# Second-branch gates ahead of the differential attention's q, k, v pieces in a hybrid encoder's dense order

## The chip, the cores and the metric

One core of a Trainium2 chip. The metric is the device time in microseconds of one execution of the whole program; the time of a kernel is the median of its runs.

## The reference

Two sequences of 256 and 512 tokens (768 in all, width 1024) go through two layers with the same weights, all in float32. A layer is a token mixer and a SwiGLU. The mixer computes

```
h = rms_norm(x) ; proj = h @ w_in
A: q, k normed per head, rotary; three dilated sliding windows (6 heads of 64); merge by softmax denominators
B: u = silu(conv(b_c)); q, k = u @ b_wq, u @ b_wk; mLSTM forward and backward (4 heads of 128); norm; * sigmoid(b_o)
C: q, k normed per head, rotary; differential attention (4 heads); norm
gates = sigmoid(gate_pre)            # three branches x 1024 channels
x = x + (sum_b gates_b * (o_b @ w_branch_b)) @ w_out
x = x + (silu(hg) * hu) @ w_ffn_out  # [hg, hu] = rms_norm(x) @ w_ffn_in
```

## The kernel before, in words

Every product of activations and weights is made of three matmuls, from a high and a low part of each operand (lines 1931 to 1933 in `product`; line 2012 in the SwiGLU's loop). The weights come in sub-chunks of 128 x 1024 through three buffers (`wraw`): SP loads one (line 862), ScalarE copies it to the high part (`split`, line 1209), VectorE subtracts for the low part (line 1517). Four sub-chunks are a chunk; two chunks are held at a time. `split_plan` spreads the four splits of chunk c over the dense steps of chunk c - 1.

The work of a layer is one list, STEPS, made by `schedule` (line 360), and every engine walks it in this order: TensorE, ScalarE, VectorE and POOL each do their own part of a step when they come to it, so each engine's queue is in the order of the list. There are two kinds of steps.

- **Dense steps**, in the hand-written list `dense`: a `piece` (one 128-token tile times 384 or 512 columns, 24 matmuls), a `bc` or `gate` step (128 columns of a weight times half of all tokens, 24 matmuls of 384 columns), `bg`, `turn` (transposes), `branch` and `wout`. Their outputs rotate through three PSUM banks, so a dense step waits for the evacuation of the one three before it. Output is staged in three slots (`stage`), stored to DRAM by POOL (line 929), and read again later.
- **Side steps**, in `side_order`: attention A, the mLSTM of B, attention C. They go between the dense steps. A side step has a gap: `schedule` puts it after so much dense work, counted by `dense_cost` (3.9 for a gate, 5.2 for a piece of 512 columns) since the last side step with a gap; half-done steps are rounded with ROUND = 0.45.

The evacuations of the dense steps that the change touches differ. A gate: ScalarE makes a sigmoid of three activations (lines 1218 to 1220); VectorE does nothing. A c piece of q or k: ScalarE squares from PSUM (line 1262), VectorE sums per head (line 1551), ScalarE makes the reciprocal root (lines 1213 and 1214), VectorE scales, multiplies the gain and rotates (lines 1558 to 1570). A c piece of v: one copy on ScalarE (line 1272). There are 16 gate steps a branch (8 of 128 columns, two halves of the tokens) and 18 c pieces (q, k, v of 6 tiles).

The mLSTM side steps. First the gate scans on VectorE: `b_scan` 0 and 1 beside the merges of A, `b_scan` 2 ahead of `b_early` and `b_conv` 0, and `b_scan` 3 after the next dense step. (`b_early` has POOL load conv_in, line 1062; `b_conv` is three VectorE operations, the last at line 1722, and a sigmoid on ScalarE.) `b_columns` (TensorE, line 2093) transposes the scans' results and waits for all four (line 1705 is a scan's last operation). Then come 8 units, one for each head of each sequence: units 0 to 3 are the heads of the short sequence (two tiles), 4 to 7 of the long one (four tiles). A unit u is

- `b_qk` (TensorE, line 2107): waits for the silu (line 1729) and for `b_h`, VectorE's result of the unit before (line 1778); ScalarE copies it out of PSUM
- `b_norm` u - 1 (VectorE, lines 1785 to 1790), `b_decay` (VectorE adds masks, line 1743; ScalarE's exponentials, lines 1364 to 1368), `b_conv` u + 1
- `b_score` (TensorE, line 2116): VectorE multiplies scores and decays (lines 1754, 1755); ScalarE makes the output gate's sigmoid; then `b_silu` u + 1
- `b_out` (TensorE, line 2131): waits for those products; VectorE divides (lines 1768 to 1778) and sets `b_h`; ScalarE squares (line 1377)

The gap ahead of `b_qk` is 8 for units 1 to 3 and 4 otherwise, ahead of `b_score` 4, ahead of `b_out` 8.

The dense order now is: A's pieces, bc, bg, bvo, the gates of branch 0, the c pieces, the gates of branches 1 and 2, then the branches. So `b_scan` 3 and units 0 to 2 lie beside the c pieces, units 3 to 6 beside the gates of branch 1, and unit 7 beside those of branch 2.

Of the kernel before, what the change touches and what calls it, by code (L numbers as in the profile page):

```python
# [27 lines left out]
KD = D // P  # L28
# [39 lines left out]
def chunk_list():  # L68

    chunks = []  # L70
    for g in range(A_G):
        for part in A_PART:
            col = part * A_G * A_W + g * A_W
            w = A_W + BG_W if len(chunks) == C_BG else A_W
            chunks.append(("a", [("in", 2 * j, 2, col, w) for j in range(4)]))
    chunks.append(("bc", [("in", 0, 8, COL_B + h * P, P) for h in range(B_H)]))
    for i in (1, 2):
        chunks.append(("bvo", [("in", 2 * j, 2, COL_B + i * B_W, B_W) for j in range(4)]))
    gates = [("gate", [("in", 0, 8, COL_GATE + (4 * i + j) * P, P) for j in range(4)]) for i in range(6)]
    chunks += gates[0:2]  # L80
    for i in range(3):
        chunks.append(("c", [("in", 2 * j, 2, COL_C + i * C_W, C_W) for j in range(4)]))
    chunks += gates[2:6]
    for b in range(3):
        chunks.append(("branch", [("branch", *MIX_ROWS[b], 2 * j * P, 2 * P) for j in range(4)]))
    for h in range(2):
        chunks.append(("out", [("wout", 2 * j, 2, h * 512, 512) for j in range(4)]))
    return chunks


CHUNKS = chunk_list()
FIRST_SUB = [sum(len(s) for _, s in CHUNKS[:c]) for c in range(len(CHUNKS) + 1)]
C_BC, C_BVO, C_C, C_BRANCH, C_OUT = 9, 10, 14, 21, 24
C_GATE = (12, 13, 17, 18, 19, 20)
BG_SUBS = range(FIRST_SUB[C_BG], FIRST_SUB[C_BG + 1])
FFN_SUB0 = FIRST_SUB[-1]
ALL_SUBS = FFN_SUB0 + 6 * GROUPS
# [9 lines left out]
def chunk_of(s):  # L107
# [6 lines left out]
    if kind == "gate":  # L114
        return C_GATE[(8 * s[1] + s[2]) // 4], s[2] % 4
    if kind == "branch":
# [186 lines left out]
def side_order():  # L303

    order = list(A_ORDER) + [(("m_load",), 3), (("a_merge", 0), 9)]
    beside = [[], [("b_rows",)], [], [("b_gates",)], [("b_soft",), ("b_scan", 0)], [("b_scan", 1)]]
    for t in range(NT):
        order += [(("a_merge", t + 1), 0)] if t + 1 < NT else []
        order += [(x, 0) for x in beside[t]]
        order.append((("turn", 0, t), 6 if t else 10))  # L310
    order += b_order() + [(("turn_load", 1, 0), 0), (("turn_load", 1, 1), 0)] + c_order()
    order.insert(3, (("c_lam_load",), 0))
    order.insert([x for x, _ in order].index(("a_turn", 2)), (("c_lambda",), 0))
    return order


def dense_cost(s):

    if s[0] == "piece":
        return 3.9 if s[1] < 9 else 5.2  # L320
    if s[0] == "turn":
        return 0.8
    if s[0] == "bg":
        return 0.4
    if s[0] == "turn_load":
        return 0
    if s[0] == "branch":
        return 0.5 * MIX_ROWS[s[1]][1]
    return 3.9


def side_needs(s):

    kind = s[0]
    if kind == "a_load":
        g = PREPS[s[1]][0]
        if g == 0:
            t = last_tile(s[1])
            return ("piece", 2, t + 1) if t + 1 < NT else ("piece", 3, 0)
        return ("piece", 6, 1) if g == 1 else ("bc", 1, 1)  # L340
    if kind == "b_rows":
        return ("bg", 1)
    if kind == "c_fold":
        return ("piece", C_C + 2, NT - 1)
    if kind == "c_norm" and s[1] >= 4:
        return ("c_flip", s[1] - 4)
    return None
# [12 lines left out]
def schedule():  # L360
    steps = [("piece", 0, 0), ("first", 4), ("norm", 2), ("rms", 4), ("piece", 0, 1), ("first", 5), ("norm", 3), ("rms", 5),
             ("piece", 0, 2), ("first", 6), ("norm", 4), ("piece", 0, 3), ("first", 7), ("norm", 5), ("piece", 0, 4),
             ("piece", 0, 5)]
    steps += [("piece", 1, t) for t in range(NT)]
    dense = [("piece", 2, t) for t in range(NT)] + [("piece", c, t) for c in range(3, 9) for t in range(NT)]
    dense += [("bc", h, q) for h in range(B_H) for q in range(2)] + [("bg", q) for q in range(2)]
    dense += [("piece", c, t) for c in range(C_BVO, C_BVO + 2) for t in range(NT)]
    dense += [("gate", 0, d, q) for d in range(KD) for q in range(2)]
    dense += [("piece", c, t) for c in range(C_C, C_C + 3) for t in range(NT)]
    dense += [("gate", b, d, q) for b in (1, 2) for d in range(KD) for q in range(2)]  # L370
    for d in range(KD):
        dense += [("branch", 0, d, q) for q in range(2)]
        if d < NT:
            dense.append(("turn", 1, d))
        if d + 2 < NT:
            dense.append(("turn_load", 1, d + 2))
    dense += [("branch", 1, d, q) for d in range(KD) for q in range(2)]
    dense += [("branch", 2, d, q) for q in (1, 0) for d in range(KD)]
    side, gone, since = side_order(), set(), 0
    flips, normed, flipped, folded, spent = list(range(len(C_HEADS))), {}, 0, 0, 0  # L380
    while dense or side or flips:
        if flips and flips[0] in normed and ("gate", 2, KD - 1, 1) in gone and (
                spent >= max(normed[flips[0]] + 8, flipped + 3, folded + 3) or not dense or not side and dense[0] == ("branch", 2, 0, 0)):
            steps.append(("c_flip", flips.pop(0)))
            gone.add(steps[-1])
            flipped = spent
            continue
        ready = bool(side) and (side_needs(side[0][0]) is None or side_needs(side[0][0]) in gone)
        d = dense[0] if dense else None
        blocked = d is None or (d[0] == "branch" and (  # L390
            ("turn", d[1], NT - 1) if d[1] < 2 else ("c_flip", 3 if d[3] else 7)) not in gone) or (
            d[0] == "turn" and ("b_out", len(B_UNITS) - 1) not in gone)
        if ready and (blocked or since + ROUND * dense_cost(d) * (side[0][1] > 0) >= side[0][1]):
            step, gap = side.pop(0)
            if gap:
                since = 0
        else:
            assert not blocked, side[0]
            step = dense.pop(0)
            since += dense_cost(step)  # L400
            spent += dense_cost(step)
        steps.append(step)
        gone.add(step)
        if step[0] == "c_fold":
            folded = spent
        if step[0] == "c_scale":
            normed[step[1]] = spent
    done = 0
    for i, (t, h) in enumerate(WOUT):
        steps.append(("wout", t, h))  # L410
        if (t, h) == (2, 0):
            steps.append(("ffn_split",))
        if done < NT and i >= WOUT.index((FFN_TILES[done], 1)):
            steps.append(("rms", NT + done))
            if done:
                steps.append(("norm", NT + done - 1))
            done += 1
    steps += [("rms", NT + t) for t in range(done, NT)] + [("norm", 2 * NT - 1)]
    return steps


STEPS = schedule()
FIRST_STEPS = [("rms", 0), ("first", 0), ("first", 1), ("rms", 1), ("first", 2), ("first", 3), ("norm", 0), ("rms", 2),
               ("norm", 1), ("rms", 3)]
# [1857 lines left out]
```

## Time and profile before

| what | us |
|---|---|
| runs: median (lowest, highest) | 3198.19 (3196.94, 3200.71) |
| the profiled execution | 3194.62 |
| its span in the trace | 3192.8 |
| one mLSTM unit beside c pieces, units 1 and 2 of layer 0 (from one b_out to the next) | 30.41 |
| one mLSTM unit beside gates, units 5 and 6 of layer 0 | 26.29 |

The span is the part of the profiled execution between its first and last instruction. All times of the trace count from the span's start; layer 0 runs from 0 to some 1580 us, layer 1 behind it with the same steps. Line numbers are those of the kernel before. PE is TensorE, DVE VectorE, ACT ScalarE, POOL GpSimd, SP the queue of weight loads. A matmul's recorded duration is longer than the distance between two of them, because they are pipelined; the length of a step is read from start to start.

### The profile page before, as it was taken

How to read it: one execution, taken by the hardware profiler on the slowest of the kernel's cores; microseconds unless marked ns; L12 is line 12 of the kernel's file. 1: busy time of each engine (PE TensorE's matmuls, PEld its weight loads, DVE VectorE, ACT ScalarE, POOL GpSimd, SP SyncE). 2: the span in 40 equal slices, each digit the busy share in tenths (PEclk: the TensorE clock that was granted, in tenths of full speed). 3: DMA queues.
4: the chain of work that ended last, by engine and by line, in shares of the span. 5: the costliest groups of instructions: out<-in, count | busy, mean ns of one | idle time of the engine just before them, and what ended most of it. 6: DMA issues, size and time to landing. Idle time of an engine off the chain costs nothing.

```text
span 3192.8 us, 45229 instructions
## 1 busy us (share of the span) xinstructions
PE 3121.2 (98%) x17568; PEld 2879.7 (90%) x17568; DVE 1540.5 (48%) x3147; ACT 1184.1 (37%) x2666; POOL 509.8 (16%) x879
## 2 busy tenths in 40 slices
PE   7999999999999999999999999999999999999999
PEld 7999998898888999999999998988887989999998
DVE  4545237654565343443564452475545643443434
ACT  4334444466542221111233444444755422111211
POOL 1111322122251000000012124212223500000000
PEclk9999999999999999999999999999999999999999
DMA  5334444444484221211233344434334831212212
GB/s 193 116 119 122 141 135 147 135 130 121 133 204 137 66 79 40 79 59 59 77 129 124 95 145 140 144 123 143 119 113 149 214 121 49 80 59 59 79 39 73
DMA packets 273466, 358.49 MB, mean 112 GB/s; under 512 B 27536, under 2 KB 210000, under 8 KB 273288
## 3 DMA queue, kind: packets, MB, share of 16 engines
q1 hardware_dynamic: 213736, 179.41, 19.1%
q0 software_dynamic: 59552, 176.68, 17.8%
q8 instruction: 115, 1.88, 0.2%
q14 instruction: 63, 0.52, 0.1%
HBM read 264.42 MB, written 91.59 MB: 112 GB/s over the span
## 4 chain that ended last, share of the span: by engine, by line
PE 85%; DVE 5%; ACT 4%; issue 3%; DMA 2%; POOL 1%; SPq 0%; ACTq 0%; POOLq 0%; DVEq 0%
PE ps L2012 21%; PE ps L1931 18%; PE ps L1933 18%; PE ps L1932 18%; PE ps L2083 2%; PE ps L2131 1%; PE ps L2068 1%; PE ps L2057 1%; PE ps L2157 1%; PE ps L2116 1%; PE ps L2045 1%; ACT arena L1314 1%; DVE c_s L1811 1%; PE ps L2179 1%; DVE wl L1517 1%
## 5 line engine op out<-in xcount | busy, mean ns | idle before, releaser
L1931 PE MATMUL ps<-wh,xh 128*128 128x384 f32 (+2 forms) x1440 | 532.0, 369 | 4.9 <-DVE stage L1596 2.9
L1933 PE MATMUL ps<-wh,xl 128*128 128x384 f32 (+2 forms) x1440 | 518.1, 360 | 0.0
L1932 PE MATMUL ps<-wl,xh 128*128 128x384 f32 (+2 forms) x1440 | 517.4, 359 | 0.0
L1931 PE MATMUL ps<-xh,wh 128*128 128x384 f32 x1280 | 445.8, 348 | 11.4 <-DVE stage L1596 3.8
L1517 DVE TENSOR_TENSOR wl<-wraw,wh 128x1024 fp32r<-128x1024 f32 (+2 forms) x208 | 232.6, 1120 | 463.4 <-ACT wh L1209 463.3
L1933 PE MATMUL ps<-xh,wl 128*128 128x384 f32 x1280 | 430.3, 336 | 0.0
L1932 PE MATMUL ps<-xl,wh 128*128 128x384 f32 x1280 | 429.9, 336 | 0.0
L2012 PE MATMUL ps<-xl,wh 128*128 128x384 f32 x1280 | 325.4, 335 | 0.0
L2012 PE MATMUL ps<-xh,wl 128*128 128x384 f32 x1280 | 325.3, 335 | 0.0
L2012 PE MATMUL ps<-xh,wh 128*128 128x384 f32 x1280 | 325.1, 335 | 0.0
L1881 DVE SCALAR_TENSOR_TENSOR arena<-arena,ps 128x768 f32<-128x768 f32 x44 | 42.0, 954 | 546.0 <-ACT arena L1466 546.0
L1931 PEld LDWEIGHTS ps<-wh,xh 128*128 128x128 f32 x1440 | 272.7, 189 | 32.1 <-DVE stage L1596 3.6
L1933 PEld LDWEIGHTS ps<-wh,xl 128*128 128x128 f32 x1440 | 272.2, 189 | 23.7
L1932 PEld LDWEIGHTS ps<-wl,xh 128*128 128x128 f32 x1440 | 273.0, 190 | 21.7
L1931 PEld LDWEIGHTS ps<-xh,wh 128*128 128x128 f32 x1280 | 241.9, 189 | 20.1 <-issue 8.1
L1932 PEld LDWEIGHTS ps<-xl,wh 128*128 128x128 f32 x1280 | 242.0, 189 | 4.0 <-issue 3.8
L1466 ACT ACTIVATE arena<-ps 128x768 f32<-128x768 f32 x44 | 35.8, 814 | 560.0 <-PE ps L2012 534.3
L1933 PE MATMUL ps<-wh,ol 128*128 128x512 f32 x624 | 243.5, 390 | 0.0
L1932 PE MATMUL ps<-wl,oh 128*128 128x512 f32 x624 | 243.4, 390 | 0.0
L1931 PE MATMUL ps<-wh,oh 128*128 128x512 f32 x624 | 243.1, 390 | 0.0
L1933 PEld LDWEIGHTS ps<-xh,wl 128*128 128x128 f32 x1280 | 241.3, 189 | 0.0
L929 POOL DMA_DIRECT2D qkv_a<-stage x108 | 59.0, 547 | 1119.8 <-ACT stage L1272 798.8
(233 smaller groups left out, 5194.9 us busy)
## 6 DMA issues: line engine op xcount, KB each, us to landing
wraw<-in_w_in SPq DMA_DIRECT2D x96, 512.0 KB, 3.8
wraw<-in_w_ffn_in SPq DMA_DIRECT2D x88, 512.0 KB, 4.0
wraw<-in_w_in SPq DMA_DIRECT2D x72, 384.0 KB, 3.3
wraw<-in_w_ffn_out SPq DMA_DIRECT2D x44, 512.0 KB, 3.9
qkv_a<-stage POOLq DMA_DIRECT2D x108, 192.0 KB, 2.2
gate_t<-stage POOLq DMA_DIRECT2D x96, 192.0 KB, 2.2
stage<-gate_t POOLq DMA_DIRECT2D x78, 192.0 KB, 3.9
mix_t<-stage POOLq DMA_DIRECT2D x52, 192.0 KB, 3.6
```

Of the source, the lines that this page charges most:

```text
L929: pool.dma_start(dst, src).then_inc(stored[m % SLOTS], 16)
L1314: ins = act.activation(pr, pr, ACT.Exp, bias=a_o[:, i, A_W + h:A_W + h + 1], scale=-1.0, accum_out=a_o[:, i, A_W + A_H + h:A_W + A_H + h + 1])
L1466: act.activation(f_e[:, ft, :].rearrange("p (h n) -> p h n", h=2), ps[:, bank:bank + 2, 0:HALF_TOK], ACT.Tanh, scale=0.5).then_inc(f_ex, 1)
L1517: dve.tensor_tensor(wl[:, half, j, 0:w], wraw[:, n % RAW, 0:w], wh[:, half, j, 0:w].bitcast(F32), ALU.subtract).then_inc(w_lo, 1)
L1811: dve.tensor_reduce(c_s[:, u % 4, 0:2], side[:, 0:1024].rearrange("p (m n) -> p m n", m=2)[:, :, 0:n * P], AX_X, ALU.max, negate=True).the ...
L1881: fch.link(dve.scalar_tensor_tensor(e2, e2, 1.0, ps[:, bank:bank + 2, 0:HALF_TOK], ALU.add, ALU.mult))
L1931: pe.matmul(out, ah, bh, start=first, stop=False)
L1932: pe.matmul(out, ah, bl, start=False, stop=False)
L1933: return pe.matmul(out, al, bh, start=False, stop=last)
L2012: mm = pe.matmul(pair[0:cols, q, 0:HALF_TOK], w[:, half, j, sl_], v[:, k, q * HALF_TOK:(q + 1) * HALF_TOK], start=(k == 0 and w is wh and ...
L2045: mm = pe.transpose(side[:, A_FOLD + i * P:A_FOLD + (i + 1) * P], a_in[:, r, i // 3, (i % 3) * P:(i % 3 + 1) * P], ident[:, :])
L2083: mm = pe.matmul(side[:, o:o + HD], a_pt[:, u % 2, at:at + P], a_in[:, p % 3, 2, h * HD:(h + 1) * HD], start=(i == 0), stop=(i == nk - 1))
```

## The change

In the list of weight chunks the two chunks of the second branch's gates (branch 1) go ahead of the three c chunks, and the chunk numbers follow: the c pieces are chunks 16 to 18 (14 to 16 before), the gates of branch 1 are chunks 14 and 15 (17 and 18 before). In the dense order the 16 gate steps of branch 1 come directly after those of branch 0, and the 18 c pieces behind them. The side list, its gaps and the planner are as before.

```diff
--- before.py
+++ after.py
@@ -77,10 +77,10 @@
     for i in (1, 2):
         chunks.append(("bvo", [("in", 2 * j, 2, COL_B + i * B_W, B_W) for j in range(4)]))
     gates = [("gate", [("in", 0, 8, COL_GATE + (4 * i + j) * P, P) for j in range(4)]) for i in range(6)]
-    chunks += gates[0:2]
+    chunks += gates[0:4]
     for i in range(3):
         chunks.append(("c", [("in", 2 * j, 2, COL_C + i * C_W, C_W) for j in range(4)]))
-    chunks += gates[2:6]
+    chunks += gates[4:6]
     for b in range(3):
         chunks.append(("branch", [("branch", *MIX_ROWS[b], 2 * j * P, 2 * P) for j in range(4)]))
     for h in range(2):
@@ -90,8 +90,8 @@
 
 CHUNKS = chunk_list()
 FIRST_SUB = [sum(len(s) for _, s in CHUNKS[:c]) for c in range(len(CHUNKS) + 1)]
-C_BC, C_BVO, C_C, C_BRANCH, C_OUT = 9, 10, 14, 21, 24
-C_GATE = (12, 13, 17, 18, 19, 20)
+C_BC, C_BVO, C_C, C_BRANCH, C_OUT = 9, 10, 16, 21, 24
+C_GATE = (12, 13, 14, 15, 19, 20)
 BG_SUBS = range(FIRST_SUB[C_BG], FIRST_SUB[C_BG + 1])
 FFN_SUB0 = FIRST_SUB[-1]
 ALL_SUBS = FFN_SUB0 + 6 * GROUPS
@@ -365,9 +365,9 @@
     dense = [("piece", 2, t) for t in range(NT)] + [("piece", c, t) for c in range(3, 9) for t in range(NT)]
     dense += [("bc", h, q) for h in range(B_H) for q in range(2)] + [("bg", q) for q in range(2)]
     dense += [("piece", c, t) for c in range(C_BVO, C_BVO + 2) for t in range(NT)]
-    dense += [("gate", 0, d, q) for d in range(KD) for q in range(2)]
+    dense += [("gate", b, d, q) for b in range(2) for d in range(KD) for q in range(2)]
     dense += [("piece", c, t) for c in range(C_C, C_C + 3) for t in range(NT)]
-    dense += [("gate", b, d, q) for b in (1, 2) for d in range(KD) for q in range(2)]
+    dense += [("gate", 2, d, q) for d in range(KD) for q in range(2)]
     for d in range(KD):
         dense += [("branch", 0, d, q) for q in range(2)]
         if d < NT:
```

## Rows read from the trace of the kernel before

**Rows 1.** The page, busy time of each engine: us, share, instructions.

```profile
PE 3121.2 (98%) x17568; PEld 2879.7 (90%) x17568; DVE 1540.5 (48%) x3147; ACT 1184.1 (37%) x2666; POOL 509.8 (16%) x879
```

**Rows 2.** Busy time by stretch, both layers; the first line names the columns.

```profile
core 0: us, PE busy (x) PEld busy (x) DVE busy (x) ACT busy (x) POOL busy (x), PEclk, DMA share, GB/s
...
540.25:549.12 8.87, 8.87 (x49) 7.56 (x50) 7.08 (x16) 2.65 (x8) 2.11 (x4) 0.81 0.30 91
567.26:597.67 30.41, 30.41 (x143) 25.41 (x142) 23.19 (x61) 13.44 (x36) 6.17 (x10) 1.00 0.34 106
...
676.43:702.72 26.29, 26.29 (x151) 23.43 (x150) 14.84 (x34) 17.63 (x45) 5.74 (x9) 1.00 0.41 123
...
2121.15:2131.57 10.42, 10.42 (x49) 8.76 (x50) 7.07 (x16) 2.65 (x8) 3.63 (x6) 0.67 0.33 94
```

**Rows 3.** The chain that ended last, layer 0: start us, us, what.

```profile
523.39 4.38 DMA arena<-conv_in
...
530.58 0.59 ACT stage L1262
...
535.95 1.13 DVE arena L1701
...
676.43 4.47 PE ps L2131 x40
```

**Rows 4.** Timeline of TensorE: start, us, line, operation, tiles, [idle before, releaser].

```profile
520.95 0.48 PE L1931 MATMUL ps<-wh,xh 128*128 128x512 f32 x1
...
540.25 1.83 PE L2093 MATMUL ps<-ident,arena 4*128 4x4 f32 x24 [2.69 <-DVE arena L1705]
...
2121.15 2.18 PE L2093 MATMUL ps<-ident,arena 4*128 4x4 f32 x24 [3.32 <-DVE arena L1705]
```

**Rows 5.** Timeline of ScalarE, layer 0: two gates' sigmoids and a split.

```profile
516.80 0.49 ACT L1218 ACTIVATE stage<-ps 128x384 f32<-128x384 f32 x1 [1.76 <-PE ps L1933]
...
520.96 0.49 ACT L1218 ACTIVATE stage<-ps 128x384 f32<-128x384 f32 x1 [1.61 <-PE ps L1933]
...
522.47 0.47 ACT L1294 ACTIVATE oh<-ps 128x384 fp32r<-128x384 f32 x1
...
532.36 1.04 ACT L1209 ACTIVATE wh<-wraw 128x1024 fp32r<-128x1024 f32 x1
```

**Rows 6.** Timeline of VectorE, layer 0: a c piece's head norms, a split.

```profile
531.19 0.69 DVE L1551 TENSOR_REDUCE head_s<-stage 128x8 f32<-128x512 f32 x1 [1.87 <-ACT stage L1262]
...
534.73 1.22 DVE L1517 TENSOR_TENSOR wl<-wraw,wh 128x1024 fp32r<-128x1024 f32 x1
```

**Rows 7.** Timelines of TensorE and VectorE, layer 0: end of unit 1.

```profile
597.51 1.50 PE L2131 MATMUL ps<-arena 128*128 128x129 f32 x12
...
607.24 0.43 DVE L1778 TENSOR_TENSOR arena<-arena 128x256 f32<-128x256 f32 x1
...
609.77 1.02 PE L2107 MATMUL ps<-arena 128*128 128x256 f32 x4
```

**Rows 8.** Timelines of VectorE, ScalarE, layer 0: unit 4's b_out to unit 5's score.

```profile
680.94 0.17 DVE L1768 COPY unit_s<-ps 128x8 f32<-128x8 f32 x1 [1.59 <-PE ps L2131]
...
683.11 0.69 DVE L1778 TENSOR_TENSOR arena<-arena 128x512 f32<-128x512 f32 x1
...
685.59 0.47 ACT L1218 ACTIVATE stage<-ps 128x384 f32<-128x384 f32 x1
...
689.30 0.69 DVE L1785 TENSOR_TENSOR arena<-arena,unit_s 128x512 f32<-128x512 f32 x1
...
693.09 0.40 ACT L1364 ACTIVATE arena<-arena 128x128 f32<-128x128 f32 x1 [3.99 <-DVE arena L1743]
...
698.04 0.69 DVE L1754 TENSOR_TENSOR arena<-ps,arena 128x512 f32<-128x512 f32 x1 [2.63 <-ACT arena L1368]
...
699.70 0.47 ACT L1218 ACTIVATE stage<-ps 128x384 f32<-128x384 f32 x1
...
701.23 0.68 DVE L1729 TENSOR_TENSOR arena<-arena 128x512 f32<-128x512 f32 x1
```

## Prediction

> **What bounds the kernel now.** I read the page's table of engines first: TensorE is busy 98% of the span, VectorE 48%, ScalarE 37% [rows 1]. So the end is set by TensorE's in-order queue, and a reordering can only add or remove gaps in it; the matmuls themselves stay the same. Then I read busy time by stretch, over the part of layer 0 that the change reorders [rows 2]. With c pieces beside a two-tile unit of the mLSTM, VectorE is busy 23.19 of 30.41 us; with gates beside a four-tile unit 14.84 of 26.29 us. TensorE has no gap in either stretch. So two heavy things, the pieces' head norms and the four-tile units, are now kept apart. The one gap of TensorE in the part that the change reaches first is at the transposes of line 2093, which wait 2.69 us for VectorE's last scan in layer 0 and 3.32 us in layer 1 [rows 4]. After each the granted clock falls to its lower level (1.2 GHz) for a while: its mean is 0.81 over 8.87 us in layer 0 and 0.67 over 10.42 us in layer 1 [rows 2], so 8.87 x 0.19 = 1.7 us and 10.42 x 0.33 = 3.4 us of work at full clock are lost. The chain of waits says why the scan is late: the load of conv_in lands at 527.8, then come the convolution, ScalarE's sigmoid, the square of the first c piece at 530.58, and scan 3 starts only at 535.95 [rows 3].
>
> **The side order stays.** The planner's costs are 3.9 for a gate and 5.2 for a c piece. A side step with gap 4 comes after one dense step by either cost, one with gap 5 after one, one with gap 8 after two (3.9 + 0.45 x 3.9 is under 8, as is 5.2 + 0.45 x 5.2). So every side step keeps its place counted in dense steps, but a gate lasts 4.16 us on TensorE (from one gate's first activation to the next, [rows 5]) and a c piece 5.5 us (three of them from 520.95 to the beginning of the wait, 540.25 - 2.69 = 537.56, [rows 4]). In all, 16 gates change places with 18 pieces; their matmuls, DMAs (a weight load for every sub-chunk, a store for every step) and copies keep their count. SP's loads keep their order by number and stand against the same steps, and POOL's stores keep their place in its queue; a gate's store can wait behind the load of nmx as a piece's does today, with three stage slots in between, so I cost both at nothing. If that cover failed, ScalarE would wait for a stage slot, and TensorE, two banks further on, for ScalarE.
>
> **Term A, the scans.** Removed from VectorE ahead of scan 3: one piece's norms, 3.54 us from reduce to end [rows 6]. Added on ScalarE: a gate's sigmoid, 1.51 us [rows 5], before it may split the next weights, and VectorE's own split stands behind that split and ahead of the scan. So from 530.58: 1.5 (sigmoid) + 1.0 (ScalarE's split, [rows 5]) + 1.15 (VectorE's split, [rows 6]) = 534.2, and a scan of 4.3 us (535.95 to 540.25) ends at 538.5, 1.7 us sooner than now. TensorE meanwhile has three gates in place of three pieces and arrives at 520.95 + 3 x 4.16 + 0.1 = 533.5, 4.0 us sooner. The gap grows by 2.3 us, to 5.0. The clock loses again after it; as the gap only gets longer, I leave the loss at 1.7 and 3.4 us (bounds per layer: 0 more, or layer 1's 3.4 in both).
>
> **Term B, the first unit after the swap.** The c pieces with head norms (q and k, 12 of the 18) now lie beside unit 3 and the four-tile units 4 and 5. In unit 3 the steps from b_qk to b_out are those of unit 1 today: piece, b_score, piece, piece, b_out. Today VectorE is behind there: TensorE begins b_out at 597.51, and VectorE is through with its result only at 607.24 + 0.43 = 607.67, 10.2 us later [rows 7]. That costs nothing today, because two pieces stand between b_out and the next b_qk at 609.77 [rows 7]. In the new order only one does (the gap before b_qk is 4 from unit 4 on, 8 before). TensorE would be at b_qk 4 at 609.77 - 5.5 = 604.3, and 607.67 is 3.4 us later; the next unit's convolution of four tiles, also ahead in the queue, adds some tenths. I take 3.6 us.
>
> **Terms C to E, units 4 and 5.** The template is the four-tile unit between b_out 4 and b_out 5 today [rows 8], where the gates cost VectorE nothing; I put pieces into it, and count from the moment when VectorE's b_out result is ready (683.8 there).
> - VectorE and ScalarE, unit 4: squares and rstd 1.2 (1.8 for four tiles, 683.8 to 685.59; unit 3 has two), the piece's square 0.6 [rows 3], its norms 3.54, a split 1.15, norm and decay masks 3.0 (3.8 for four tiles, 689.30 to 693.09, less half of a norm), ScalarE's decays and the convolution's sigmoid 6.6 (693.09 to 699.70), then, behind them on ScalarE, the next piece's square 0.6, norms 3.54, split 1.15, score 3.2 (698.04 to 701.23): 24.6 us until b_out 4 may start.
> - TensorE in that time: b_qk and b_score with their edges 5.2 (26.29 [rows 2] - 4 x 4.16 for four gates - 4.4 for b_out [rows 3]), and three pieces of 5.45: 21.5 us. **C** is a wait of 3.1 us.
> - Then VectorE has silu 0.65, two pieces' norms 7.1, a split 1.15 and the b_out operations 2.85 (680.94 to 683.8), in all 11.75 us, while TensorE has b_out 4.4 and one piece 5.5. **D** is 1.85 us at b_qk 5.
> - Unit 5 again, four tiles before it, one split fewer: 1.8 + 0.6 + 3.54 + 1.15 + 3.8 + 6.6 + 0.6 + 3.54 + 3.2 = 24.85 against 21.5: **E** is 3.35 us, at b_out 5.
> From there the pieces are v, a plain copy without norms, so units 6 and 7 run as today. The clock also falls after such waits; what it loses between C and E is hidden, because VectorE and ScalarE set the pace there. After E it shows: 1.7 us, as after the like gap of layer 0 (bounds 0 and 3.4).
>
> **The sum.** Per layer 2.3 + 3.6 + 3.1 + 1.85 + 3.35 + 1.7 = 15.9 us; two layers 32 us. The profiled execution took 3194.62 us (span 3192.8), the median of the runs shown is 3198.19; 3194.6 + 32 = 3226.6 for the one, 3230 for the other, which I give.
>
> **A rule against this sum.** [Rows 2] show that by stretches the kernel has unlike loads. The Trainium skill, Perfetto Trace Analysis, section Optimization Strategy, says that a kernel whose most loaded engine changes over time may gain by interleaving such stretches. Light gates beside the scans would be such an interleaving, and by it the gap at line 2093 and its clock loss go. The trace agrees for the scans alone; for the units the change does the opposite.
>
> **The rivals.**
> 1. Faster: the scans gain. The place is scan 3; it decides whether it ends sooner by more than TensorE arrives sooner. If the gap closed, 2.69 + 1.7 + 3.32 + 3.4 = 11 us would go: 3187 us. For it: a piece's norms leave VectorE ahead of the scan. Against: 1.7 us sooner against 4.0. Chance 0.07. The rule of the Trainium skill above is this rival.
> 2. Slack takes up B to E: the pieces do not fall behind, as the state of the queues at the swap is better than today's unit 1 (the gates before leave VectorE idle). Then only A is left, 2 x 2.3 = 4.6: 3203 us, within the bound of no change. For it: VectorE is 76% busy in [rows 2], not 100%. Against: ScalarE and VectorE wait for each other in order, so the chain counts and not the share. Chance 0.13, with 0.02 in it for a planner that shifts the side steps after all.
> 3. B is real, but the chain of C to E is shorter by the 3 us that separate it from TensorE's time: 2 x (2.3 + 3.6) = 12: 3210 us. Chance 0.2.
> 4. Every wait also draws layer 1's clock loss into the open: 2 x (14.2 + 3.4 after E + 6 after B, C and D together) = 47: 3245 us. Chance 0.1.
> The forecast has 0.5.
>
> **The numbers.** The likeliest case gives 3230 us. The range of 8 in 10 leaves out rivals 1 and 2 and takes in 3 and 4: 3206 to 3246. About 0.2%, 6.4 us, is what a measurement of this kernel can tell from no change. Faster by more: 0.07; within it: 0.14; slower by more: 0.79.
>
> **What would show it.** In the new profile TensorE's wait at line 2093 is about 5 us for VectorE's scan, later waits of 3 to 4 us stand at line 2107 (b_qk 4, for the b_out result), twice at line 2131 (b_out 4 and 5, for VectorE's products) and a shorter one at 2107 (b_qk 5). VectorE is busy some 23 us of a unit there. If line 2093 shows no wait, A is wrong; if 2107 and 2131 show none, B to E are, and the kernel is as fast as before. If units 0 to 2 beside the gates show waits, I missed a load on ScalarE.

## The result, and the profile after

| kernel | median (lowest to highest), us | runs | ratio to before [95% interval] |
|---|---|---|---|
| before | 3197.57 (3190.68 to 3200.71) | 4 | |
| after | 3228.74 (3225.09 to 3232.55) | 4 | 1.0102 [1.0088, 1.0116] |

The change makes the kernel 31 us slower. The two profiled executions took 3194.62 and 3228.67 us (spans 3192.8 and 3226.6): 34.05 us more, which is what the rows below have to add up to. The kernel before has one run more here than in the table ahead of the prediction. Line numbers are the same in both kernels.

First the page of the kernel after, busy time of each engine.

```profile
PE 3134.6 (97%) x17568; PEld 2888.2 (90%) x17568; DVE 1540.3 (48%) x3147; ACT 1185.5 (37%) x2666; POOL 509.7 (16%) x879
```

Against [rows 1] the counts are equal and VectorE, ScalarE and POOL work as long as before. TensorE is busy 13 us longer with the same instructions: that is matmuls at the lower clock. The rest, some 20 us, is gaps. TensorE's waits in layer 0 from 440 to 850 us say where (engine, line, releaser; total, times, longest):

```profile
PE ps L2107 <- DVE arena L1778: 5.2, 2, 3.8
PE ps L2093 <- DVE arena L1705: 5.0, 1, 5.0
PE ps L2131 <- DVE arena L1755: 3.2, 2, 3.1
```

The first and third have no counterpart before in this stretch, and the second was 2.69 [rows 4]. TensorE's timeline puts each at its step; the first six rows are layer 0 (`b_columns`, then `b_out` 3, `b_qk` 4, `b_out` 4, `b_qk` 5, `b_out` 5), the last three `b_columns`, `b_qk` 4 and `b_out` 5 in layer 1:

```profile
537.96 2.72 PE L2093 MATMUL ps<-ident,arena 4*128 4x4 f32 x24 [5.01 <-DVE arena L1705]
...
639.93 1.60 PE L2131 MATMUL ps<-arena 128*128 128x129 f32 x12
...
650.77 3.75 PE L2107 MATMUL ps<-arena 128*128 128x512 f32 x4 [3.77 <-DVE arena L1778]
...
675.33 4.73 PE L2131 MATMUL ps<-arena 128*128 128x129 f32 x40 [0.17 <-DVE arena L1755]
...
687.02 1.95 PE L2107 MATMUL ps<-arena 128*128 128x512 f32 x4 [1.48 <-DVE arena L1778]
...
711.85 7.51 PE L2131 MATMUL ps<-arena 128*128 128x129 f32 x40 [3.06 <-DVE arena L1755]
...
2138.57 2.72 PE L2093 MATMUL ps<-ident,arena 4*128 4x4 f32 x24 [5.13 <-DVE arena L1705]
...
2251.50 3.75 PE L2107 MATMUL ps<-arena 128*128 128x512 f32 x4 [3.77 <-DVE arena L1778]
...
2312.58 7.57 PE L2131 MATMUL ps<-arena 128*128 128x129 f32 x40 [3.07 <-DVE arena L1755]
```

Each wait over 3 us is followed by the lower clock level (1.2 GHz). Busy time by stretch, columns as in [rows 2]: from `b_columns` on, from `b_qk` 4, from `b_qk` 5, `b_out` 5 itself, and from `b_out` 4 to `b_out` 5; then, in layer 1, from `b_columns` on, from `b_qk` 4 on, and `b_out` 5.

```profile
537.96:546.23 8.27, 8.27 (x48) 8.25 (x49) 2.27 (x7) 0.31 (x2) 4.05 (x6) 0.66 0.61 175
...
650.77:660.67 9.90, 9.90 (x28) 6.67 (x29) 7.39 (x22) 4.58 (x14) 2.38 (x4) 0.72 0.30 94
...
687.02:694.31 7.29, 7.29 (x29) 5.34 (x30) 4.32 (x9) 4.59 (x16) 0.54 (x1) 1.00 0.04 11
...
711.85:719.12 7.27, 7.27 (x40) 7.27 (x41) 2.81 (x3) 0.00 (x0) 0.00 (x0) 0.60 0.64 180
...
675.33:711.85 36.52, 31.98 (x148) 24.61 (x148) 25.99 (x63) 19.44 (x49) 6.83 (x11) 0.99 0.36 109
...
2138.57:2146.95 8.38, 8.38 (x48) 8.36 (x49) 2.39 (x9) 0.31 (x2) 4.04 (x6) 0.65 0.60 180
...
2251.50:2261.50 10.00, 10.00 (x29) 6.76 (x30) 7.46 (x23) 4.69 (x14) 2.48 (x4) 0.72 0.30 95
...
2312.58:2320.00 7.42, 7.42 (x41) 7.42 (x42) 2.82 (x3) 0.00 (x0) 0.00 (x0) 0.60 0.62 177
```

A stretch's length times one minus its mean clock is the work lost: 8.27 x 0.34 = 2.8 us behind line 2093 (1.7 in [rows 2]), 9.90 x 0.28 = 2.8 behind `b_qk` 4, 7.27 x 0.40 = 2.9 in `b_out` 5. Behind the wait of 1.48 us the clock stayed at its upper level. From `b_out` 4 to `b_out` 5 VectorE is busy 25.99 us, against 14.84 between the same two steps in [rows 2], and TensorE 31.98 of 36.52. (The steps are numbered from 0: what the table ahead of the prediction calls units 1 and 2, and 5 and 6, runs from `b_out` 0 to 1 and from `b_out` 4 to 5.)

What keeps VectorE at `b_qk` 4 is seen in its own timeline (after; `b_out` 3 is on TensorE from 639.93 on). Between the silu (line 1729) and the division (from line 1768) stand the norms of the two q pieces ahead of `b_out` 3, and a split:

```profile
639.79 0.68 DVE L1729 TENSOR_TENSOR arena<-arena 128x512 f32<-128x512 f32 x1
640.39 0.67 DVE L1551 TENSOR_REDUCE head_s<-stage 128x8 f32<-128x512 f32 x1
...
643.93 1.22 DVE L1517 TENSOR_TENSOR wl<-wraw,wh 128x1024 fp32r<-128x1024 f32 x1
645.07 0.68 DVE L1551 TENSOR_REDUCE head_s<-stage 128x8 f32<-128x512 f32 x1
...
648.61 0.15 DVE L1768 COPY unit_s<-ps 128x4 f32<-128x4 f32 x1
...
650.20 0.42 DVE L1778 TENSOR_TENSOR arena<-arena 128x256 f32<-128x256 f32 x1
```

In the kernel before VectorE has at the same place, beside gates, an idle time of 4.45 us and the split:

```profile
649.28 0.69 DVE L1729 TENSOR_TENSOR arena<-arena 128x512 f32<-128x512 f32 x1 [0.96 <-ACT arena L1220]
654.42 1.23 DVE L1517 TENSOR_TENSOR wl<-wraw,wh 128x1024 fp32r<-128x1024 f32 x1 [4.45 <-ACT wh L1209]
```

After the change TensorE would begin `b_qk` 4 at 650.77 - 3.77 = 647.0, and VectorE's division begins only at 648.61.

### The profile page after: what moved, and what is told of

Read it like the earlier page. It is cut to its first block, busy times and chain, and to the rows that moved or that the text cites. A ratio compares the mean times of both kernels' runs of the same rounds, so it can differ in the third digit from the quotient of the medians.

```text
span 3226.6 us, 45229 instructions
## 1 busy us (share of the span) xinstructions
PE 3134.6 (97%) x17568; PEld 2888.2 (90%) x17568; DVE 1540.3 (48%) x3147; ACT 1185.5 (37%) x2666; POOL 509.7 (16%) x879
## 4 chain that ended last, share of the span: by engine, by line
PE 79%; DVE 9%; ACT 5%; issue 3%; DMA 1%; POOL 1%; SPq 0%; ACTq 0%; POOLq 0%; DVEq 0%
PE ps L2012 21%; PE ps L1931 16%; PE ps L1933 16%; PE ps L1932 16%; PE ps L2083 2%; DVE wl L1517 1%; PE ps L2131 1%; PE ps L2068 1%; PE ps L2057 1%; PE ps L2157 1%; ACT arena L1314 1%; PE ps L2045 1%; DVE stage L1561 1%; DVE stage L1558 1%; DVE head_s L1551 1%
## 5 line engine op out<-in xcount | busy, mean ns | idle before, releaser
L1932 PEld LDWEIGHTS ps<-wl,xh 128*128 128x128 f32 x1440 | 272.3, 189 | 24.6 <-issue 3.4
```

Source lines behind the costliest of these rows:

```text
L1932: pe.matmul(out, ah, bl, start=False, stop=False)
```

## The experiments

The theory: VectorE, walking the list in order with a q or k piece's norms in it, sets the pace at units 3 to 5, and the shorter gates expose the last scan. Two places, each with a clock loss behind it. The norms are work of VectorE and ScalarE by turns; the experiments move or leave out both parts together, so they don't tell how much each of the two engines weighs. The kernels ran in three groups, each beside the kernel before: the first three experiments (before: 3197.34 us, 15 runs), the next four kernels (3194.94, 17 runs) and the last two (3194.61, 11 runs). Ratios are to these.

**Half the change.** Only the first 8 of the 16 gates go ahead of the pieces. The edit, as a difference from the changed kernel (the chunk numbers follow):

```diff
-    chunks += gates[0:4]
+    chunks += gates[0:3]
...
-    dense += [("gate", b, d, q) for b in range(2) for d in range(KD) for q in range(2)]
+    dense += [("gate", 0, d, q) for d in range(KD) for q in range(2)]
+    dense += [("gate", 1, d, q) for d in range(4) for q in range(2)]
     dense += [("piece", c, t) for c in range(C_C, C_C + 3) for t in range(NT)]
+    dense += [("gate", 1, d, q) for d in range(4, KD) for q in range(2)]
```

> Only the first 8 of the 16 gates go ahead of the c pieces. Then the scans still lie beside gates, but the pieces with head norms lie beside units 1 to 3 (two tiles) and the four-tile units see only v pieces and gates. Theory of two places (the scans at line 2093, and apart from them the head norms beside four-tile units): the wait at 2093 is 5.0 us in each layer as after the change, no wait of over 1 us at lines 2107 and 2131; the time is before + 2 x 2.3 + about 2 us of clock, some 3204 us. Rival of one place (the late scans set VectorE and ScalarE back, and the later waits are their echo): the later waits come again and the time is near 3229 us.

Measured 3206.51 us (3203.08 to 3209.98), ratio 1.0034 [1.0021, 1.0048]: two places. Its waits in layer 0 (lines are 2 higher in this kernel):

```profile
PE ps L2095 <- DVE arena L1707: 5.0, 1, 5.0
PE ps L2133 <- DVE arena L1757: 2.2, 2, 1.5
```

The first place is paid in full with half the gates. The second has shrunk to two waits, of 0.69 us at `b_out` 2 and 1.48 us at `b_out` 3; the text expected none over 1 us. The four-tile units, beside v pieces and gates, wait for nothing at these lines.

**The pieces without norms.** The changed kernel, where the q and k pieces of the differential attention are plain copies like those of v; their head norms and rotary turn are left out.

```diff
-HEADS = {s: i for i, s in enumerate([s for s in STAGED if s[0] == "piece" and (
-    A_PART[s[1] % 3] < 2 if s[1] < 9 else s[1] in (C_C, C_C + 1))])}
+HEADS = {s: i for i, s in enumerate([s for s in STAGED if s[0] == "piece" and s[1] < 9 and A_PART[s[1] % 3] < 2])}
```

(and the semaphores' counts in a layer)

> The changed kernel without the head norms and rotary of the 12 c pieces of q and k: these are copied out like v, so that part of the computation is left out. Theory of two places: the wait at 2093 stays at 5.0 us, those at 2107 and 2131 in units 4 and 5 go (each was 3.5 to 3.8 or 1.6 us), and with their loss of clock some 2 x 12 us: about 3204 us. Rival that the order of the stores or the three stage slots makes those waits: they stay, and the time is within 5 us of 3229. Rival of one place: they stay too.

Measured 3198.65 us (3195.90 to 3206.34), ratio 1.0005 [0.9996, 1.0015]. Of TensorE's waits in layer 0 one at the changed places is left (lines 1 lower):

```profile
PE ps L2092 <- DVE arena L1704: 5.1, 1, 5.1
```

So the units' waits are due to the norms, and not to the gates' order as such. The wait of the first place is as long as expected, 5.0 us in layer 1 too, and the time is below the 3204 us expected. Those two waits are some 4 us longer than before (2.69 and 3.32 [rows 4]); the interval, from 1 us less than before to 5 us more, holds that, so the total neither shows the first place nor speaks against it.

**The transposes later.** The changed kernel, with `b_columns` one dense step later; the first unit's `b_qk` then follows it directly, so that all later side steps keep their places.

```diff
-             (("b_nmx",), 4), (("b_columns",), 5)]
+             (("b_nmx",), 4), (("b_columns",), 9)]
...
-        order.append((("b_qk", u), 8 if 0 < u < 4 else GAP_B[0]))
+        order.append((("b_qk", u), 8 if 0 < u < 4 else GAP_B[0] if u else 0))
```

> The changed kernel with one more gate between scan 3 and the transposes of line 2093 (gap 9 for 5) and one less between those and b_qk 0, so that all later steps stand where they stood. Theory of two places: the wait at 2093 falls from 5.0 to about 0.9 us, its loss of clock (3.4 us of work a layer) mostly goes, b_qk 0 gets a wait of 0.5 to 1 us for ScalarE's copy, and the waits at 2107 and 2131 stay as they are: 3229 - 2 x 6.8 = 3215 us. Rival of one place: the later waits shrink with it and the time goes to 3200 us or under.

Measured 3219.31 us (3217.84 to 3221.22), ratio 1.0074 [1.0057, 1.0092]: some 9 us of 31 gone, the rest stays. Waits in layer 0, then three stretches, from `b_columns` on, from `b_qk` 4 on and `b_out` 5:

```profile
PE ps L2107 <- DVE arena L1778: 5.3, 2, 3.8
PE ps L2131 <- DVE arena L1755: 4.2, 2, 3.1
...
PE ps L2093 <- DVE arena L1705: 0.9, 1, 0.9
PE ps L2107 <- ACT arena L1335: 0.5, 1, 0.5
```

```profile
539.05:547.90 8.85, 8.36 (x53) 8.19 (x54) 2.05 (x6) 1.78 (x6) 4.62 (x7) 0.81 0.62 178
647.43:656.38 8.95, 8.95 (x29) 6.08 (x30) 6.50 (x18) 4.00 (x12) 1.43 (x3) 0.81 0.23 66
708.54:714.66 6.12, 6.12 (x40) 6.12 (x41) 2.81 (x3) 0.00 (x0) 0.00 (x0) 0.72 0.67 191
```

Three things were not expected. The clock loss behind the transposes does not mostly go: behind a wait of 0.9 us, the transposes and a wait of 0.5 us it is still 8.85 x 0.19 = 1.7 us. (The 3.4 us in the text above is read from a stretch that begins within the wait; behind the wait it was 2.8.) The clock loss behind `b_qk` 4 is here 8.95 x 0.19 = 1.7 us, not 2.8, and the wait of `b_out` 4 is longer by nearly that much: line 2131 waits 4.2 us in two, 3.1 of them at `b_out` 5, so 1.1 at `b_out` 4, not 0.17. What TensorE doesn't lose to the clock there, it waits. And in `b_out` 5, behind a wait as long as in the changed kernel, the loss is 6.12 x 0.28 = 1.7 us, not 2.9. Nothing takes that up, so about 1 us a layer of the gain is not the first place's.

**Only k without norms.** The changed kernel; q keeps its norms, k's are left out.

```diff
-    A_PART[s[1] % 3] < 2 if s[1] < 9 else s[1] in (C_C, C_C + 1))])}
+    A_PART[s[1] % 3] < 2 if s[1] < 9 else s[1] == C_C)])}
```

(and the counts, as above)

> The changed kernel, with only the k pieces of the differential attention written as plain copies: their head norms and rotary turn are left out, those of the q pieces are kept. Theory, each wait belongs to the head work just ahead of it: the wait of 3.8 us at the fifth unit's first product stays (it stands behind q's heads), those of 1.4 us and 3.1 us around the sixth unit go, and with them the loss of clock behind them (3.4 us a layer): about 8 us a layer less than the changed kernel, 3212 us. Rival, the waits of the sixth unit are the echo of the first one, a VectorE that is late once and stays late: they stay at 1 us or more each and the time is above 3220 us. Second rival, the one wait that stays grows because the next one no longer shares it: 4.5 us or more at the fifth unit.

Measured 3210.42 us (3209.10 to 3211.39), ratio 1.0048 [1.0033, 1.0063]. Waits in layer 0:

```profile
PE ps L2093 <- DVE arena L1705: 5.0, 1, 5.0
PE ps L2107 <- DVE arena L1778: 3.7, 1, 3.7
```

`b_qk` 4 waits as in the changed kernel; neither `b_out` 4 nor the sixth unit (`b_qk` 5 and `b_out` 5) waits at all. Those waits belong to k's norms and are no echo of a VectorE that was late once.

**v first.** The changed kernel with the c chunks in the order v, q, k; nothing is left out.

```diff
+C_PART = (2, 0, 1)
...
-    for i in range(3):
+    for i in C_PART:
```

(and `C_PART` where a chunk's part is looked up, and the two later chunks in the list of pieces with norms)

> The changed kernel with the three chunks of the differential attention in the order v, q, k in place of q, k, v: nothing is left out, the head work of q and k comes six dense steps later. Theory, the waits move with the head work: nothing or under 0.5 us at the fifth unit's first product (3.8 us in the changed kernel), waits of 1 to 4 us around the sixth unit as before, and new ones of 1 to 4 us around the seventh; 3222 to 3238 us. Rival, the fifth unit is tight by itself there, since its gaps of four dense steps follow gaps of eight: its wait stays at 3 us or more, with 3225 us or more.

Measured 3236.17 us (3230.63 to 3242.73), ratio 1.0124 [1.0108, 1.0141]. TensorE's timeline, layer 0 (lines 1 higher): `b_qk` 4, then `b_out` 4, `b_out` 5 and `b_out` 6.

```profile
648.56 1.88 PE L2108 MATMUL ps<-arena 128*128 128x512 f32 x4
672.37 6.37 PE L2132 MATMUL ps<-arena 128*128 128x129 f32 x40 [2.12 <-DVE arena L1756]
...
708.89 6.37 PE L2132 MATMUL ps<-arena 128*128 128x129 f32 x40 [3.07 <-DVE arena L1756]
...
746.56 6.37 PE L2132 MATMUL ps<-arena 128*128 128x129 f32 x40 [3.07 <-DVE arena L1756]
```

The wait at `b_qk` 4 is gone, and the rival that unit 4 is tight by itself with it. The waits went where the norms went, beside a third four-tile unit: one of 3.07 us at `b_out` 6 that the changed kernel doesn't have.

What the shorter gap ahead of `b_qk` from unit 4 on adds to the norms is not shown. With v pieces it makes no wait, as just seen; but the changed kernel with two pieces ahead of `b_qk` 4 and 5, as units 1 to 3 have them, has no time: in that order steps of attention C wait for each other without end.

**The kernel before, transposes later.** Two ways: the first edit of the third experiment alone, so that all later side steps come one dense step later, and both its edits. (The "merges" of the two texts are the transposes of `b_columns`, and their "four dense steps" are four units of the planner's gap, which is one dense step.)

> The kernel before with one edit: the two merges that wait for the last scan come four dense steps later, and all later side steps with them. Theory, that place is the one wait that both kernels pay and a longer cover takes it away: 2.7 us and 3.3 us of waiting and 1.7 us and 3.4 us of lost clock gone, about 11 us in all, 3187 us. Rival, the stages behind it come four dense steps later and give it back, since the last of them bound the layer: 3195 to 3203 us.

> The kernel before with the two merges four dense steps later and the first unit's product right behind them, so that all later side steps keep their places. Theory: 2.7 us and 3.3 us of waiting and 1.7 us and 3.4 us of lost clock gone, less a wait of some 0.5 us in each layer of the first unit's product for ScalarE: about 10 us less, 3188 us. Rival, the product now waits for the merges' copies by as much as was won: 3195 us or more.

The first: 3187.61 us (3184.79 to 3189.39), ratio 0.9976 [0.9967, 0.9986], 7 us less than before where 11 were expected. The second: 3203.19 us (3200.40 to 3207.47), ratio 1.0026 [1.0015, 1.0037]; the rival was right, and by more than it said. First `b_qk` 0 on TensorE in layer 0 of the first, then TensorE and ScalarE of the second:

```profile
552.49 0.89 PE L2107 MATMUL ps<-arena 128*128 128x256 f32 x3 [1.58 <-ACT arena L1335]
```

```profile
543.05 1.67 PE L2093 MATMUL ps<-ident,arena 4*128 4x4 f32 x24
551.11 2.04 PE L2107 MATMUL ps<-arena 128*128 128x256 f32 x4 [6.39 <-ACT arena L1335]
```

```profile
545.73 0.30 ACT L1213 ACTIVATE head_s<-head_s,eps 128x8 f32<-128x8 f32 x1 [2.71 <-DVE head_s L1551]
...
549.28 0.30 ACT L1213 ACTIVATE head_s<-head_s,eps 128x8 f32<-128x8 f32 x1 [2.52 <-DVE head_s L1551]
...
550.76 0.20 ACT L1335 ACTIVATE arena<-ps 128x48 f32<-128x48 f32 x1
```

The transposes wait for nothing, but ScalarE's reading of their result (a copy and an exponential, lines 1333 and 1335, 0.2 us each) stands in its queue behind the reciprocal roots of two more pieces, and each of these waits for VectorE's sums. One dense step between the transposes and the product leaves 1.58 us of that, no step 6.39 us. Beside gates, in the third experiment, the same edits left waits of 0.9 us at the transposes and 0.5 us at the product. So with the transposes one step later this place is cheaper beside gates than beside pieces. That is less than the first rival, which held it for the change as it stands.

**The scan first.** VectorE stood idle for 3.83 us ahead of the last scan in the changed kernel, for ScalarE's copy of a weight (timeline of VectorE, layer 0):

```profile
532.43 1.23 DVE L1517 TENSOR_TENSOR wl<-wraw,wh 128x1024 fp32r<-128x1024 f32 x1 [3.83 <-ACT wh L1209]
533.58 1.21 DVE L1701 TENSOR_TENSOR_SCAN arena<-wide,arena 4x512 f32<-4x512 f32 x1
```

The scan needs neither the convolution nor that split. The edit, made in the kernel after and in the kernel before:

```diff
-    order = [(("b_scan", 2), 0), (("b_early",), 0), (("b_conv", 0), 0), (("b_scan", 3), 4), (("b_silu", 0), 0),
+    order = [(("b_scan", 2), 0), (("b_early",), 0), (("b_scan", 3), 0), (("b_conv", 0), 0), (("b_silu", 0), 4),
```

> The changed kernel with the last scan ahead of the first unit's convolution, not behind it, and the planned gap of the scan moved to the step behind it, so that every later side step keeps its place. The scan needs nothing that the convolution gives; in the changed kernel VectorE stands idle 3.83 us for ScalarE's split ahead of it. Theory, 5.0 us of waiting and up to 3.4 us of lost clock in each layer are this order's alone, and the waits of the units do not hang on them: no wait at the transposes, the waits of 3.8, 1.5 and 3.1 us at the units unchanged, 3212 us (3210 to 3216). Rival, the convolution, later by a scan of 4.3 us, makes ScalarE late and TensorE waits for the first unit or for a bank in place of the transposes: 3220 us or more.

> The kernel before with the same edit: the last scan ahead of the first unit's convolution. Theory: 2.7 and 3.3 us of waiting and 1.7 and 3.4 us of lost clock gone, and no step later in exchange: 3184 to 3188 us. Rival, the convolution's delay comes back as a wait of the first unit's product: 3192 us or more.

After with it: 3215.94 us (3214.81 to 3218.10), ratio 1.0066 [1.0051, 1.0081]. Before with it: 3185.60 us (3182.59 to 3188.04), ratio 0.9971 [0.9960, 0.9982], faster than the kernels before and after. The transposes wait for nothing in either (timeline of the second, layer 0):

```profile
537.84 1.67 PE L2093 MATMUL ps<-ident,arena 4*128 4x4 f32 x24
545.41 0.89 PE L2107 MATMUL ps<-arena 128*128 128x256 f32 x3 [0.23 <-ACT arena L1335]
```

The kernel after gains some 4 us less than the waiting and clock would give. Waits in layer 0:

```profile
PE ps L2131 <- DVE arena L1755: 6.0, 3, 3.1
PE ps L2107 <- DVE arena L1778: 5.3, 2, 3.8
```

Two of the three waits of line 2131 are `b_out` 4 and 5, as in the third experiment; the one more, 1.83 us, is at `b_out` 0, which TensorE now reaches sooner. In layer 1 it is 2.46 us, and the two come to about as much as is missing. With the first place's wait taken out of both kernels they differ by 1.0066 - 0.9971 = 0.0095, 30 us, give or take 6 by the two intervals. Some 3 us of that are waits at `b_out` 0 and 1, beside gates after and beside norms before (1.83 and 2.46 us after, 0.6 a layer before); the rest fits the 28 us or so that the changed kernel's rows give for units 3 to 5 in two layers. So most of the change's cost is the norms beside units 3 to 5.

## Why the prediction was right

It was right in sign, size and place: 3230 us foretold, 3228.74 measured. Term by term, layer 0 unless said:

- **What bounds the kernel** holds: equal counts, and the end moved by TensorE's gaps and clock alone.
- **The side order stays** holds: the waits stand at the steps named, and no wait for a stage slot or a bank is new.
- **Term A** was the wait's growth by 2.3 us to 5.0. It is 5.01, and the working holds: the last scan starts at 533.58 (534.2 foretold), and TensorE arrives at 537.96 - 5.01 = 532.95 (533.5 foretold). In layer 1 the wait is 5.13, so it grew by 1.8. The clock I left at 1.7 and 3.4; it lost 2.8 and 8.38 x 0.35 = 2.9. The upper bound given there was the nearer in layer 0, and the two layers together are off by 0.6 us.
- **Term B**, 3.6 us at `b_qk` 4, measured 3.77 in both layers. VectorE was through at 650.62, 10.7 us behind the beginning of `b_out` 3 (10.2 by [rows 7]). The second and fourth experiments tie it to q's norms: it goes with all norms, and stays with q's alone.
- **Term C**, 3.1 us of waiting at `b_out` 4, is the mis-sized one: 0.17 us. The chain of VectorE and ScalarE was foretold well: from `b_qk` 4, released by the last result of unit 3, to `b_out` 4 it takes 675.33 - 650.77 = 24.6 us, against 24.6. TensorE's own time was not: 21.5 us foretold, 24.4 measured, since behind the wait of B it lost 2.8 us to the clock and reached `b_out` 4 so much later that hardly a wait remained. The prediction speaks of the clock only "between C and E", where it "is hidden, because VectorE and ScalarE set the pace there"; its sum has no clock between B and C. The same reason holds there, and so the sum was not hurt: loss and wait together are 3.0, against 3.1 foretold. The third experiment shows the exchange: 1.7 of loss and 1.1 of wait. Its sum is a little less, 2.8.
- **Term D**, 1.85 us at `b_qk` 5, measured 1.48.
- **Term E**, 3.35 us at `b_out` 5, measured 3.06. The chain from `b_qk` 5 to `b_out` 5 takes 711.85 - 687.02 = 24.8 us (24.85 foretold), TensorE's part of it 21.8 (21.5). VectorE is busy some 26 us of the unit (23 foretold), not all 36.52: it and ScalarE wait for each other, as the rows below show, ScalarE's exponentials for VectorE's masks and then VectorE's sums for ScalarE's square. C, D and E go when k's norms go.

```profile
697.75 0.40 ACT L1364 ACTIVATE arena<-arena 128x128 f32<-128x128 f32 x1 [5.30 <-DVE arena L1743]
704.97 0.69 DVE L1551 TENSOR_REDUCE head_s<-stage 128x8 f32<-128x512 f32 x1 [4.90 <-ACT stage L1262]
```

- **The clock after E**, taken as 1.7 with 3.4 as a bound, lost 2.9. Nothing takes it up: the units behind have v pieces or gates, and TensorE sets the pace.

The sum by rows is, for layer 0, 2.3 + 1.1 for the scans, then 3.8, 3.0, 1.5, 3.1 and 2.9: 17.7 us. In layer 1 the scans are 1.8 - 0.5, C is the loss of 10.0 x 0.28 = 2.8 alone, and the others are alike: 15.5. Together that is 33.2 of the 34.05 us between the two profiled executions; 32 was foretold. The largest error left is the clock after E, 1.2 us a layer too small, and D and E, 0.7 us too large, took back half of it; that much of the nearness is luck.

Of the rivals, the first (the scans gain) failed as the text argued, by when TensorE arrives, though its gain can be had by the later transposes or the earlier scan. The second (slack) and third (C to E shorter) fall by the rows at lines 2107 and 2131. The fourth (all clock losses show) fails between B and D: of the three waits there only B's is followed by a loss, and that loss takes the place of C's wait. The rule from the Trainium skill, Perfetto Trace Analysis, section Optimization Strategy, speaks of interleaving stretches whose most loaded engine differs. By its letter it doesn't apply here: TensorE is busy all of both stretches of [rows 2], 30.41 of 30.41 and 26.29 of 26.29 us, and what differs is the load of VectorE. Read for VectorE, the pairing was already there in the kernel before, the pieces, heavy for VectorE, beside its light two-tile units, and undoing it cost most of the 31 us.

## What to carry over

When dense work is reordered under a fixed list of side work, don't ask how busy the second engine is, but where its in-order queue stands when the first engine reaches its next dependent step. Add up the queue between two such steps, and compare it with the first engine's time over the same steps. In this kernel heavy evacuations belong beside light side steps with long gaps, and a scan that depends on nothing recent belongs ahead of the work that waits for a load.

## What the runs showed of the hardware

- A clock loss and a wait can stand for each other. Behind `b_qk` 4 the mean granted clock was 0.72 with a wait of 0.17 us at the next `b_out`, and 0.81 with 1.1 us, in kernels whose work there is the same: 3.0 and 2.8 us of loss and wait together. With v first the row below is `b_out` 4 and the piece begun behind it: 7.63 x 0.22 = 1.7 us are lost, and `b_qk` 5, where the changed kernel waits 1.48 us, doesn't wait. Taking a clock loss away in a stretch that other engines pace gives little.
- A wait need not be as long as the 2.69 us of [rows 4] to draw the clock down. With v first, one of 2.12 us did:

```profile
672.37:680.00 7.63, 7.63 (x47) 7.38 (x48) 6.21 (x16) 2.45 (x6) 0.56 (x1) 0.78 0.11 41
```

  After the 1.48 us of D it stayed at its upper level; after waits of 0.9 and 0.5 us with the transposes between (the third experiment) it fell. The same wait of 3.77 us was followed by a loss of 2.8 us in one kernel and 1.7 in another, and that of 3.07 us by 2.9 and 1.7. So neither the fall nor its price is told by the length of one wait.
- Two operations of 0.2 us each on ScalarE, busy 37% of the span, held TensorE up for 6.39 us, because they stood in ScalarE's queue behind work that waited for a third engine, VectorE.
